# Sparse attention of a decode batch: two blocks of queries, written two sequences ahead, and page numbers read before the buffer waits

### What is the reference?

```python
def nsa_block(q, g, q_pos, kc, vc, c_end, ks_t, vs_t, cover, kw, vw, w_pos, rel_table):
    ...
    s_c = jnp.einsum('bqhgd,bnhd->bhgqn', q, kc).astype(f32) * scale + bias_2d(dist_c)
    p_c = masked_softmax(s_c, dist_c >= 0)
    o_c = jnp.einsum('bhgqn,bnhd->bqhgd', p_c.astype(vc.dtype), vc)
    imp = jnp.einsum('bhgqn,nj->bhqj', p_c, cover)
    ...
    _, idx = lax.top_k(score, min(SLC_TOPN, n_sel))
    ...
    s_s = jnp.einsum('bqhgd,bhqkd->bhgqk', q, kg).astype(f32) * scale + b_s
    p_s = masked_softmax(s_s, (s_pos <= q_pos[:, None])[:, :, None])
    o_s = jnp.einsum('bhgqk,bhqkd->bqhgd', p_s.astype(vg.dtype), vg)
    s_w = jnp.einsum('bqhgd,bkhd->bhgqk', q, kw).astype(f32) * scale + bias_2d(dist_w)
    p_w = masked_softmax(s_w, (dist_w >= 0) & (dist_w < WINDOW) & (w_pos[None, :] >= 0))
    o_w = jnp.einsum('bhgqk,bkhd->bqhgd', p_w.astype(vw.dtype), vw)
    return g[..., 0:1] * o_c + g[..., 1:2] * o_s + g[..., 2:3] * o_w
```

### Which lines change?

`QB` becomes two blocks, `QBs[0]` and `QBs[1]`, one for even and one for odd sequences. ScalarE fills both before the pipeline starts, as soon as GpSimd has cleared each; from then on it fills the block of sequence b+2 after the copies of sequence b and before the exponentials of sequence b+1. TensorE takes the block of its sequence, and waits in `scores` until VectorE has read the scores before from PSUM. The engines no longer wait for all of GpSimd's masks at the start of the stage: TensorE and VectorE wait just before their first use. In all three page loaders an engine reads all the page numbers of a batch into registers, then waits for the buffer, then issues the DMAs.

```diff
--- before.py
+++ after.py
@@ -1026,12 +1026,14 @@
 
         def load_pages(eng, pages, g, s, to, src, sig, used=None):
 
+            numbers = []
             for p in range(NPG):
                 at = (2 * g + s) * NPG + p
                 cell = pages[0:1, at:at + 1] if isinstance(at, int) else pages[0:1, bass.ds(at, 1)]
-                page = eng.value_load(cell, min_val=0, max_val=NPOOL - 1)
-                if p == 0 and used is not None:
-                    eng.wait_ge(*used)
+                numbers.append(eng.value_load(cell, min_val=0, max_val=NPOOL - 1))
+            if used is not None:
+                eng.wait_ge(*used)
+            for p, page in enumerate(numbers):
                 dst = to[s][:, p]
                 if len(dst.shape) == 3:
                     dst = dst.rearrange("p a n -> p (a n)")
@@ -1957,12 +1959,15 @@
 
 
             n = 2 * g + i
-            for p in range(NPG * s, NPG * s + NPG):
+            span = range(NPG * s, NPG * s + NPG)
+            numbers = []
+            for p in span:
                 at = g * (2 * NPG) + p
-                page = eng.value_load(pages[0:1, at:at + 1], min_val=0, max_val=NPOOL - 1)
-                src = io["cmp_k"] if i == 0 else io["cmp_v"]
-                if p == NPG * s and n >= 2:
-                    eng.wait_ge(c_low.sem, c_low.at(n - 1))
+                numbers.append(eng.value_load(pages[0:1, at:at + 1], min_val=0, max_val=NPOOL - 1))
+            src = io["cmp_k"] if i == 0 else io["cmp_v"]
+            if n >= 2:
+                eng.wait_ge(c_low.sem, c_low.at(n - 1))
+            for p, page in zip(span, numbers):
                 eng.dma_start(C[i][:, p, :, :, :].rearrange("p v a s -> p (v a s)"),
                               src[bass.ds(page, 1), :, :].rearrange("a p n -> p (a n)"))\
                     .then_inc((value_in if s else page_in)[i].sem, 16)
@@ -2510,7 +2515,7 @@
                 VS = tile("VS", [P, NPG, 256])
                 VW = tile("VW", [P, 4, 256])
                 VN = vsvw[0:LS, 0, :]
-                QB = tile("QB2", [P, 2, P])
+                QBs = [tile(f"QB2{i}", [P, 2, P]) for i in range(2)]
                 pT = tile("pT2", [P, 15, P])
                 free = H[:].rearrange("p k n -> p (k n)")
                 work = [free[:, 0:NS + NW + NC], tile("z1", [P, NS + NW + NC])[:]]
@@ -2529,19 +2534,21 @@
                 zwp = PS[:, 3:5, :].rearrange("p a n -> p (a n)")[:, 0:NW]
                 zcp = PS[:, 2, 256:256 + NC]
                 block = stage.enter_context(nc.Block(no_gpsimd_drain=True))
-                BUILT = 12
+                BUILT = 13
 
                 def load(eng, b, what, sig, used=None):
 
                     i = sig[1]
                     src = io["slc_kT"] if what == "keys" else io["slc_v"]
                     span = {"keys": range(NPG), "first values": range(HALF), "values": range(HALF, NPG)}[what]
+                    numbers = []
                     for p in span:
                         at = b * NPG + p
                         cell = pages[0:1, at:at + 1] if isinstance(at, int) else pages[0:1, bass.ds(at, 1)]
-                        page = eng.value_load(cell, min_val=0, max_val=NPOOL - 1)
-                        if p == span[0] and used is not None:
-                            eng.wait_ge(*used)
+                        numbers.append(eng.value_load(cell, min_val=0, max_val=NPOOL - 1))
+                    if used is not None:
+                        eng.wait_ge(*used)
+                    for p, page in zip(span, numbers):
                         dst = KS[i][:, p, :, :].rearrange("p a n -> p (a n)") if what == "keys" else VS[:, p, :]
                         eng.dma_start(dst, src[bass.ds(page, 1), :, :].rearrange("a p n -> p (a n)"))\
                             .then_inc(sig[0].sem, 16)
@@ -2573,7 +2580,8 @@
                     def pick(t, op, base, pattern, mult, fill=0.0):
                         step(pool.affine_select(out=t, in_=t, compare_op=op, fill=fill, base=base, pattern=pattern,
                                                 channel_multiplier=mult))
-                    step(pool.memset(QB[:], 0.0))
+                    for q in QBs:
+                        step(pool.memset(q[:], 0.0))
                     step(pool.memset(same_q, 0.0))
 
                     for d in range(-3, 4):
@@ -2612,6 +2620,8 @@
 
                         pe.wait_ge(page_in[i].sem, page_in[i].at(LOADED - i * (LOADED // 2)) + b * (LOADED // 2))
                         pe.wait_ge(seq_ready.sem, seq_ready.at(1) + b)
+                        pe.wait_ge(scaled.sem, scaled.at(0) + 2 * b)
+                        QB = QBs[i]
 
                         for t in range(2):
                             mm = nc.tensor.matmul(zcp, QB[:, t, :], KC[:, t, bass.ds(b * 64, NC)] if not
@@ -2634,6 +2644,7 @@
                                                   start=(t == 0), stop=(t == 1))
                         mm.then_inc(logit_ready.sem, 1)
 
+                        pe.wait_ge(pool_step.sem, pool_step.at(BUILT))
                         pe.wait_ge(keep_ready.sem, keep_ready.at(1) + b)
                         nc.tensor.matmul(PS[:, 5, 0:NC], same_q, pc, start=True, stop=True).then_inc(chosen.sem, 1)
 
@@ -2668,16 +2679,15 @@
                         pe.wait_ge(tail_ready.sem, tail_ready.at(1) + b)
                         nc.tensor.transpose(PS[:, 6, 0:P], out_rows, ident[:]).then_inc(summed.sem, 1)
 
-                    pe.wait_ge(pool_step.sem, pool_step.at(BUILT))
                     pipeline(pe, scores, values)
 
                 @block.scalar
                 def _(act):
-                    def scores(b, i):
+                    def queries(b, i):
+
                         at = bass.ds(b * LS + NPR, LS) if not isinstance(b, int) else \
                             slice(LS * b + NPR, LS * b + NPR + LS)
-
-                        act.wait_ge(logit_ready.sem, logit_ready.at(0) + b)
+                        QB = QBs[i]
                         for kvh in range(2):
                             r = slice(64 * kvh, 64 * kvh + 64)
                             for t in range(2):
@@ -2685,6 +2695,8 @@
                                 last = nc.scalar.activation(QB[r, t, c:c + 32].rearrange("p (g q) -> p g q", g=4),
                                                             Q2[r, 4 * t:4 * t + 4, at], ACT.Copy)
                         last.then_inc(seq_ready.sem, 1)
+
+                    def scores(b, i):
                         st = stats[i]
                         act.wait_ge(centre_ready.sem, centre_ready.at(1) + 2 * b)
                         nc.scalar.activation(zc[i], zc[i], ACT.Exp, bias=st[:, 0:1], accum_out=st[:, 1:2])\
@@ -2718,9 +2730,14 @@
 
                     def values(b, i):
                         copies(b, i)
+                        if not isinstance(b, int):
+                            act.wait_ge(logit_ready.sem, logit_ready.at(1) + b)
+                            queries(b + 2, i)
                         if not isinstance(b, int) or b + 1 < NB:
                             exps(b + 1, 1 - i)
-                    act.wait_ge(pool_step.sem, pool_step.at(BUILT))
+                    for b in range(2):
+                        act.wait_ge(pool_step.sem, pool_step.at(b + 1))
+                        queries(b, b)
                     pipeline(act, first, values)
 
                 @block.vector
@@ -2767,6 +2784,7 @@
                         step(nc.vector.tensor_reduce(drop[:, 0:14], w, AX.X, ALU.add))
 
                         step(nc.vector.tensor_reduce(st[:, 8:9], drop[:, 0:14], AX.X, ALU.min))
+                        dve.wait_ge(pool_step.sem, pool_step.at(BUILT))
                         step(nc.vector.scalar_tensor_tensor(out=hit, in0=drop[:, 0:14], scalar=st[:, 8:9],
                                                             in1=block_no[:, 1:15], op0=ALU.is_le, op1=ALU.mult))
                         step(nc.vector.tensor_reduce(st[:, 9:10], hit, AX.X, ALU.max))
@@ -2793,7 +2811,6 @@
                             src = PS[r, 6, 0:P].rearrange("p (t k g q) -> p t k g q", t=2, k=2, g=4)[:, :, kvh, :, :]
                             to = OT[r, :, at].rearrange("p (t g) q -> p t g q", t=2)
                             nc.vector.tensor_copy(to, src).then_inc(out_read.sem, 1)
-                    dve.wait_ge(pool_step.sem, pool_step.at(BUILT))
                     pipeline(dve, scores, values, step, 20)
                     dve_step.count = step.n
             pool_step.close(pool_step.count)
```

### Where does the old version spend its time?

The page is one execution under the profiler, slowest core; times in us unless marked ns, Lnnn a source line. Parts: engine busy times, 40 slices in busy tenths (PEclk is TensorE's granted clock), DMA queues, the critical chain, the costliest instruction groups (busy, mean ns, idle before and its releaser), DMA issues. The chain is left out here.

```text
span 1877.7 us, 33691 instructions
## 1 busy us (share of the span) xinstructions
PE 1680.7 (90%) x13802; PEld 1506.4 (80%) x13802; DVE 804.5 (43%) x1046; ACT 654.0 (35%) x938; POOL 116.7 (6%) x242
## 2 busy tenths in 40 slices
PE   4999999985478999999999999979887677999999
PEld 3999999963346899999999999868653344699999
DVE  2434435233235544445444344134364553344434
ACT  3333334332221333334333334353354232233332
POOL 0000000012310000000000000023101121000000
PEclk8999999987779999999999999979968787999999
DMA  9596446357953554344853345155183563544330
GB/s 385 209 269 282 150 165 270 136 202 291 351 200 116 224 190 169 135 179 147 333 228 145 135 180 195 49 178 167 58 324 136 172 203 108 199 166 172 137 135 29
DMA packets 72420, 353.15 MB, mean 188 GB/s; under 512 B 11567, under 2 KB 36927, under 8 KB 56416
## 3 DMA queue, kind: packets, MB, share of 16 engines
q1 hardware_dynamic: 60880, 316.91, 45.7%
q0 software_dynamic: 11264, 33.76, 5.7%
q10 hardware_dynamic: 144, 0.59, 0.1%
HBM read 344.60 MB, written 18.03 MB: 193 GB/s over the span
## 5 line engine op out<-in xcount | busy, mean ns | idle before, releaser
L458 DVE TENSOR_TENSOR sb_Wlow<-sb_ring,sb_Whigh 128x2048 fp32r<-128x2048 f32 x158 | 362.0, 2292 | 417.5 <-ACT sb_Whigh L455 417.5
L455 ACT ACTIVATE sb_Whigh<-sb_ring 128x2048 fp32r<-128x2048 f32 x158 | 301.5, 1910 | 313.8 <-PE PS L546 183.5
L546 PE MATMUL PS<-sb_Hhigh,sb_Whigh 128*128 128x320 f32 x1344 | 226.0, 310 | 0.7 <-DVE sb_Wlow L458 0.7
L546 PE MATMUL PS<-sb_Hlow,sb_Whigh 128*128 128x320 f32 x1344 | 224.4, 309 | 0.0
L546 PE MATMUL PS<-sb_Hhigh,sb_Wlow 128*128 128x320 f32 x1344 | 224.4, 309 | 0.0
L546 PEld LDWEIGHTS PS<-sb_Hhigh,sb_Whigh 128*128 128x128 f32 x1344 | 203.5, 188 | 3.1 <-issue 2.2
L546 PEld LDWEIGHTS PS<-sb_Hlow,sb_Whigh 128*128 128x128 f32 x1344 | 204.1, 188 | 0.0
L546 PEld LDWEIGHTS PS<-sb_Hhigh,sb_Wlow 128*128 128x128 f32 x1344 | 204.0, 188 | 0.0
L650 ACT ACTIVATE sb_H<-PS 128x320 f32<-128x320 f32 x88 | 38.5, 437 | 406.6 <-PE PS L546 394.6
L693 DVE TENSOR_TENSOR sb_H<-sb_H,PS 128x320 f32<-128x320 f32 x88 | 42.9, 488 | 241.4 <-ACT sb_H L650 241.4
L546 PE MATMUL PS<-sb_Ghigh,sb_Whigh 128*128 128x320 f32 x704 | 119.1, 309 | 0.0
(11 more groups left out here) (426 smaller groups left out, 2080.6 us busy)
## 6 DMA issues: line engine op xcount, KB each, us to landing
sb_ring<-w_slots SPq DMA_DIRECT2D x119, 2048.0 KB, 8.4
sb_s_K<-sb_kT SPq DMA_DIRECT2D x32, 256.0 KB, 6.7
sb_s_K<-sb_kT POOLq DMA_DIRECT2D x32, 256.0 KB, 5.8
sb_s_V<-sb_v SPq DMA_DIRECT2D x32, 256.0 KB
sb_s_V<-sb_v POOLq DMA_DIRECT2D x32, 256.0 KB, 5.8
sb_KS<-slc_kT SPq DMA_DIRECT2D x64, 128.0 KB, 2.2
sb_C<-cmp_k POOLq DMA_DIRECT2D x32, 128.0 KB, 3.0
sb_C<-cmp_k SPq DMA_DIRECT2D x32, 128.0 KB, 2.7
```

Of the source, the lines that this page charges most:

```text
L455: nc.scalar.activation(Ws[0][:, b], columns, ACT.Copy).then_inc(high_done.sem, 1)
L458: nc.vector.tensor_tensor(Ws[1][:, b], columns, Ws[0][:, b], ALU.subtract).then_inc(low_done.sem, 1)
L546: mm = nc.tensor.matmul(to, Ws[w][:, b, q % KT, i, :], ins[x][:, q, :], start=(first and (w, x) == PASSES[0] and q == tiles[0]), stop=(las ...
```

### How long did it take before?

| | value |
|---|---|
| median of three runs | 1877.6 us |
| lowest and highest run | 1866.06, 1878.69 us |
| the profiled execution's own time | 1879.26 us |
| its span | 1877.7 us |
| mean granted TensorE clock, of full speed | 0.934 |
| busy: TensorE, VectorE, ScalarE, GpSimd | 90%, 43%, 35%, 6% |
| 1450 to 1578 us (samples' sparse attention): TensorE busy | 87.25 of 128 us, granted clock 0.79 |
| 400 to 545 us (mostly stick-breaking of samples): TensorE busy | 80.11 of 145 us, granted clock 0.76 |
| 1200 to 1345 us (mostly compression): TensorE busy | 131.80 of 145 us, granted clock 0.88 |

### Faster or slower?

About level: a run takes 0.43% less time than it did.

The kernel after takes 1862.55 us (median of 15 runs), the kernel before 1870.54 us in 15 runs that alternate with them: the ratio is 0.9957, with a 95% interval of 0.994 to 0.9975. That is 8.0 us less, 4.7 to 11.2 by the interval. The median of before that stands ahead of the prediction, 1877.6 us, came from three runs, and the profiled execution of before took longer (1879.26 us, with a span of 1877.7 us) than any of the 15 timed runs. The profiled execution of after has a span of 1858.7 us.

What follows compares the result with a forecast made beforehand. In the samples' sparse attention TensorE was held by ScalarE's query copies, 25.9 us in seven waits, with SyncE's page issue close behind. Terms of 9 + 7 + 1 = 17 us gave 1861 us, range 1847 to 1872.

Steps and rivals of the forecast that it cites:

- The start, 4 us: Start of the samples' sparse attention: of TensorE's 6.57 us wait only the block's first clear remains, about 4 us earlier.
- The second sequence, 5 us: Samples' sparse attention, second sequence: loses most of its 8.6 us wait, but keys are still being issued; 5 us counted.
- The six steps, 7 us between the cases of 4 and 14: Samples' sparse attention: 4 us if batched reads cost as single ones, 14 us if they overlap; undecided, 7 taken.
- case of 4 us: Six steps of the samples' sparse attention: reads in a row cost as singly, a step falls only to 14.6 or 15.
- the other six: TensorE's waits before the compressed scores besides the 8.6 us one: 17.3 us together, 2.9 each, not coming back whole.
- Stick-breaking, 1 us gained: Stick-breaking attention: TensorE waits 3.0 us in all for pages; batching the reads gives 1 us.
- a danger for the sparse stage: Batches' first pages start some 6 us later; keys landing 2 us later in seven steps cost 14 us: 1883 us.
- Compression, nothing: Compression: bound by TensorE, so the change gives nothing there.

### Why the gain was 8 us and not 17

The forecast was 1861 us, from 1877.6, by a sum of 17 us saved; measured were 1862.55 us, but the kernel before, run beside it, took 1870.54, and the gain was 8.0 us (4.7 to 11.2). That the absolute time came out within 2 us of the forecast is luck: the first median of the kernel before, from three runs, was 7 us high, and the gain was forecast at twice its size.

The main cause of the measured outcome: the second block of queries, filled two sequences ahead, and the waits moved with it. With these alone and the page numbers read as before, the kernel took 1863.51 us, 8.6 us less than before (ratio 0.9954, 0.9935 to 0.9972). In its trace 4.3 us of that are the earlier start of the samples' sparse attention, and 5.6 us are in that stage, 3.6 of them before its second sequence. The steps themselves hardly moved (15.36 us instead of 15.49), as the waits for ScalarE turned into waits for the window keys. The batched reads of page numbers alone changed nothing that can be measured (ratio 1.0005, 0.9985 to 1.0025), since they give 2.5 to 3.3 us in the samples' sparse attention and take 3.5 to 5.5 us in the samples' stick-breaking attention (100.5 to 102.5 us in the three traces with all the reads batched, 96.8 to 97.1 in the three with none batched in that stage).

Point by point, each with what the traces show:

- **The start, 4 us: right.** The first scores came 4.3 us earlier after the stage before them (5.1 instead of 9.4 us after its last transposes), as they wait for one clear and a copy and not for all of GpSimd's masks.
- **The second sequence, 5 us: mis-sized, 1.7 us.** The prediction saw that the keys would be the limit but not where they land. From the first scores to the second took 15.9 us before and 14.2 after, and the wait of 9.61 us was ended by the DMA of the window keys, issued at 1450.46 us, 7.6 us after the first scores, behind eight key pages that didn't start before 1446.46. With single reads of page numbers the gap was 12.3 us, the window keys issued 7.9 us after the first scores. But batching isn't what made the difference: with all reads of this stage batched just the same, and single reads only in the other two stages, the window keys were issued 7.6 us after the first scores too and the gap was 12.4 us. The 1.8 us lie between the issue of the window keys and the scores that wait for them, 6.6 us against 4.8, and why is open.
- **The six steps, 7 us between the cases of 4 and 14: mis-sized, 3.8 us.** The prediction couldn't tell whether reads overlap when they are batched. They don't: a number costs about 0.68 us in a batch and a page's issue 0.52 us after it, 1.20 us together, which is what a page cost before. So its case of 4 us came true. The new queries gave 0.8 us of it (a step of 15.36 us with single reads), the batches the rest: from one sequence's first key page to the next's SyncE took 15.2 us with single reads and 14.8 with batches, each the mean of four, and the step fell to 14.85. That SyncE is the limit was right, and is shown: with the last four key pages of each sequence read and issued by GpSimd the step fell to 13.20 us and the kernel took 1853.32 us, 18.2 us less than before. And two kernels with the same code in this stage took 89.1 us for the six steps though TensorE was busy for 68.0 us in one and 64.7 in the other.
- **The waits were also read wrongly.** Of the 25.9 us in seven waits for ScalarE the prediction took one of 8.6 us for the second sequence and "the other six", 2.9 us each, for the six steps. But one of these six is the 6.57 us of the start, which its term of 4 us already counts. In the trace of before the scores of the second, third, fourth, sixth, seventh and eighth sequence wait for ScalarE like this (the fifth waits 2.64 us for the window keys):

```profile
1466.65 1.11 PE L2617 MATMUL PS<-sb_KC,sb_QB 128*128 x4 [8.62 <-ACT sb_QB L2685]
1481.47 1.11 PE L2617 MATMUL PS<-sb_KC,sb_QB 128*128 x4 [2.15 <-ACT sb_QB L2685]
1497.40 1.11 PE L2617 MATMUL PS<-sb_KC,sb_QB 128*128 x4 [2.15 <-ACT sb_QB L2685]
1528.38 1.11 PE L2617 MATMUL PS<-sb_KC,sb_QB 128*128 x4 [2.15 <-ACT sb_QB L2685]
1544.70 0.80 PE L2617 MATMUL PS<-sb_KC,sb_QB 128*128 x4 [2.15 <-ACT sb_QB L2685]
1559.60 1.08 PE L2617 MATMUL PS<-sb_KC,sb_QB 128*128 128x63 f32 x4 [2.15 <-ACT sb_QB L2685]
```

  So the six steps held 10.8 us of these waits, five of 2.15 us, and not 17.3.
- **Stick-breaking, 1 us gained: this step failed, 5.2 us were lost.** The prediction took the pages' wait of 3.0 us as something that earlier issue could only shorten. But in this stage the DMA engines were busy most of the time (a share of 0.99 or more in 9 of the first 15 windows of 4 us before, in 11 after), and a batch starts only when eight numbers have been read. In the stage's first 4 us the DMA share fell from 0.85 to 0.33. In the second step TensorE waited 3.79 us for keys instead of 0.69, and then ran its products at a granted clock of 0.50, 6.41 us instead of 3.64. With the loaders of stick-breaking and compression as before and all else as changed the stage took 96.8 us instead of 102.2, and the kernel 1857.03 us, 12.4 less than before. So it is shown that the batches cost this stage its time, but not which of them: when the numbers of the first batches were again read one by one, the share of the first 4 us came back to 0.81, and the stage took 100.2 us, which one trace each can't tell from the 100.5 us of another kernel with all of them batched. The prediction had named this very mechanism, the later first page of each batch, but only as a danger for the sparse stage.
- **Compression, nothing: right.** It took 96.7 us before and 96.2 after, and 96.2 to 97.4 in all seven traces.
- **Not forecast: the end of the sparse stage,** 22.7 us from the last scores to the last transpose instead of 26.1. In two more kernels with the same code in this stage it was 22.7 and 24.5 us, so how much of it is the change stays open. The stage as a whole took 126.0 to 126.1 us in all three.

The terms of the trace, 4.3 and 8.9 us less and 5.2 more, sum to the 8.0 us measured. So close a match is partly luck, as the traces as wholes differ by 19 us: the rest lies in stretches outside these stages, 2.4 us ahead of stick-breaking, 1.8 between it and compression, 4.4 in the prompt's sparse attention and 2.1 behind the samples' among them. In the prompt's sparse attention, whose code the change leaves alone, TensorE's granted clock was 0.81 before and 0.89 after. In stick-breaking's second step after the change (columns: window, us, busy time of TensorE, its weight loads, VectorE, ScalarE and GpSimd, granted clock, DMA share, GB/s) the clock fell behind a wait:

```profile
463.11:467.11 4.00, 0.44 (x2) 0.20 (x2) 0.51 (x3) 0.00 (x0) 3.46 (x7) 0.90 1.03 381
467.11:471.11 4.00, 3.65 (x20) 1.02 (x24) 0.00 (x0) 0.00 (x0) 1.37 (x3) 0.50 1.03 387
```

At 0.50, the lower of the two levels (1.2 GHz), a product of 512 columns took 1061 ns; on the upper (2.4 GHz), 592. The Trainium skill, page "TensorE: Matmul & The Clock Gate", Part 1, says that the gate goes by how busy TensorE has been, at 1.2 or 2.4 GHz; these rows agree, as TensorE was busy for 0.44 of 4 us before its products ran slowly.

One result is not explained by this: with only stick-breaking's first batches read singly the stages sum to 10.0 us less than before, but the timed gain was 3.4 us (0.4 to 6.2). In the other kernels, too, the sum of one trace's stages and the timed gain differ, by 1.1 to 2.2 us.

### What carries over to other kernels?

When a wait is taken away, look for the one that would have ended next: here 25.9 us of waiting for ScalarE became 17.1 us of waiting for a DMA, whose issuing engine was already busy for 15.0 us of a 15.5 us step. Count each wait once: a total over seven waits held one that another term of the forecast had used. An engine that reads a register and issues a DMA for each page is a resource of its own, and with its row shared between two engines the kernel gained 18.2 us instead of 8.0. Batching register reads ahead of a wait isn't free, as it delays the first transfer of each batch until all numbers are read: it gave 2.5 to 3.3 us where TensorE waited for the row of the issuing engine, and cost 3.5 to 5.5 us where the DMA engines were busy most of the time.

### What did the runs show of the hardware that wasn't expected?

- Eight reads of page numbers in a row took 5.4 us on SyncE, about 0.68 us each; they don't overlap, as a page costs 1.20 us with its share of the batch, the same as with a read of its own. The DMA instructions that follow start 0.52 us apart, of which the instruction is 0.34.
- The same code in the prompt's sparse attention spanned 60.1 to 64.7 us in seven profiled executions, in step with the granted clock: 64.6 to 64.7 us at 0.80 to 0.81, 61.2 at 0.85, 60.1 at 0.89. A single pair of traces can thus differ by more than twice what the kernels do, here by 19 us against 8.
- With the same code and the same times of issue, TensorE's second scores started 4.8 us after the issue of the window keys in one execution and 6.6 us in another.
